# Two blocks of a retrieval layer taken densely, with the projections of the second half in fewer steps

## The chip, the cores and the metric

The kernel runs on one core of one Trainium2 chip. The metric is the time of one execution on the device in microseconds, here the median of three runs. A profile of one more execution stands beside it.

## The reference, cut to what matters

One decoder layer over 1024 tokens of width 1024, in float32: a token-mixing sublayer (a combined projection, a recurrent branch, a gated branch, an output projection, a layer norm) and then a retrieval over 16384 experts, eight heads, sixteen experts of each head and token:

```python
q = (xt @ wq).reshape(t, PEER_HEADS, 2, D_HALF)
scores = jnp.einsum('thpd,hpnd->thpn', q, sub_keys)
s1, i1 = lax.top_k(scores[:, :, 0], TOPK)
s2, i2 = lax.top_k(scores[:, :, 1], TOPK)
cand_s = s1[..., :, None] + s2[..., None, :]      # 16 x 16 pairs
top_s, pos = lax.top_k(cand_s, TOPK)              # idx = i1 * 128 + i2 of the pairs taken
gate = jax.nn.softmax(top_s, axis=-1)
h = jnp.einsum('thkd,td->thk', u_tab[idx], xb)
out = jnp.einsum('thk,thkd->td', jax.nn.gelu(h) * gate, v_tab[idx])
x = layer_norm(ALPHA * x + out)
```

Each token so needs 128 rows of 4 KB of `u_tab` and as many of `v_tab`.

## The kernel before, in words

The program is written by hand, one instruction stream for each engine, with semaphores between them. The 1024 tokens are two halves of 512, and eight blocks of 128. The first half goes through the token mixing alone (to about 360 us); from then on the retrieval of the blocks runs, and the token mixing of the second half is laid between its steps.

**The retrieval.** For a block and a head (64 pairs), `select` on VectorE picks the sixteen pairs of keys and writes `ids`; POOL copies them to `id_now` and issues indirect DMAs, each of 128 rows of 4 KB: eight rows' worth of u into the ring `u_area`, eight of v into `v_rows`. A head is two such half-heads (c = 0, 1). VectorE's `dots` multiplies each u tile with the block's tokens and sums (L1273); ScalarE takes the gelu of the eight sums (L546); VectorE's `diagonals` multiplies with the gates (`wact`, L1280) and makes eight diagonal matrices (L1286), one half-head later; TensorE's `head` adds `diag @ v` to two PSUM banks, two matmuls of 128x512 for each expert, each in two records of the profile (L888). A slot of a ring is gathered again when its dot or its matmul is done (L363). `finish` normalises a block at its end.

**The second half's token mixing.** TensorE, ScalarE and VectorE each call `phase(s)` once a half-head, with the same step s. On TensorE the phase stands ahead of the half-head's matmuls; on VectorE it stands after the dots and the `wact` of the half-head before, and ahead of `select` and the next dots. The half-heads 16 to 47 carry the eight channel tiles, four steps each (`a2_step`); 48 to 55 the output projection (`a3`); from 56 on `a4`, 18 steps: step s is the projection of query tile s (16 records of 512 columns) and the scores of tile s-1 (8 records of 128 columns) on TensorE, the copy of tile s-1 to SBUF on ScalarE, and `top_keys(s-2)` on VectorE, which waits for `sc_mm`. Weights come by SP into `w_area` slots (L261, L326, L333, L342).

Of the kernel before, what the change touches and what calls it, by code (L numbers as in the profile page):

```python
# [37 lines left out]
ALU = mybir.AluOpType  # L38
ACT = mybir.ActivationFunctionType
# [19 lines left out]
NG = NBLK * HEADS  # L59
RING = 8  # L60
LEAD = 1
# [27 lines left out]
A1_FROM = 2 * HEADS - len(A1_STEPS)  # L89
assert max(A4_FIRST_MM[A1_FROM - 1]) == QT  # L90


def build(nc, x, x_t, w_mix, w_gb, w_v, w_out, w_q, ws_t, bs, chan_d, ln_d, peer_u, peer_v, x1_d, out):
    with ExitStack() as ctx:
# [12 lines left out]
        def part(name, shape, offset):  # L107
# [5 lines left out]
                    for i, n in enumerate(("high", "low"))] for j in range(5)]  # L113
        w_area = sb("w_area", [P, 4 * QW + GBW])
# [12 lines left out]

        ws = sb("ws", [P, CT, P])
        bs_b = sb("bs_b", [P, CT, P])
        ln_gb = sb("ln_gb", [P, 2, D])  # L130
        ln2_gb = sb("ln2_gb", [P, 2, D])
        chan = sb("chan", [P, NCHAN, CT])
        xa = sb("xa", [P, CONV - 1 + HALF])
        halo = sb("halo", [P, CT, CONV - 1])
        h_last = sb("h_last", [P, CT])
        xc, gg, rr, ii, aa, a2, gu, s_a, s_b = (
            sb(n, [P, HALF]) for n in ("xc", "gg", "rr", "ii", "aa", "a2", "gu", "s_a", "s_b"))
        v_st = sb("v_st", [P, BPH, P])
# [6 lines left out]
        top_v = sb("top_v", [P, NG, 2, TOPK])  # L145
        top_i = sb("top_i", [P, NG, 2, TOPK], U16)
        ids = sb("ids", [P, NG, TOPK], U16)
        gates = sb("gates", [P, NG * TOPK])
# [13 lines left out]
        wact = sb("wact", [P, RING])  # L162
# [48 lines left out]
        fin_var, fin_std, fin = sem("fin_var"), sem("fin_std"), sem("fin")  # L211
        stored = sem("stored")
# [11 lines left out]
        def first_block_of(h, t):  # L224

            return 1 if h == 0 and tile_of(h, t) < 2 else 0

# [116 lines left out]


        @block.gpsimd
        def _(eng):
            eng.memset(ident[:, :], 0.0)
            eng.iota(iota[:, :], pattern=[[1, TOPK]], base=0, channel_multiplier=0)
            eng.drain()  # L350
            eng.affine_select(out=ident[:, :], in_=ident[:, :], compare_op=ALU.not_equal, fill=1.0,
# [8 lines left out]
            def gather(ring, landed, table, used, par, g, c, s):  # L360

                wait_alone(eng, used, g * (2 * RING) + (c * RING + s + 1))
                eng.indirect_dma_start(ring[s], None, table, bass.IndirectOffsetOnAxis(  # L363
                    ap=id_now[:, par, c * RING + s:c * RING + s + 1], axis=0)).then_inc(landed[s], 16)

            def gather_u(par, g, c):
                for s in range(RING):
                    gather(u_ring, u_in, peer_u, u_used, par, g, c, s)

            def gather_v(par, g, c):  # L370
                for s in range(RING):
                    gather(v_ring, v_in, peer_v, v_used, par, g, c, s)

            def head(par, g, first=False):
                wait_alone(eng, ids_ready, g + 1)
                eng.tensor_copy(id_now[:, par, :], ids[:, bass.ds(g, 1), :].rearrange(  # L376
                    "p a k -> p (a k)")).then_inc(id_copied, 1)

                wait_alone(eng, id_copied, g + 1)
                gather_u(par, g, 0)  # L380
                if first:
                    gather_v(par, g, 0)
                    gather_u(par, g, 1)
                else:
                    gather_v(1 - par, g - 1, 1)
                    gather_u(par, g, 1)
                    gather_v(par, g, 0)

            eng.wait_ge(o_mm, 2 * BPH)
            head(0, 0, first=True)  # L390
            head(1, 1)
            with eng.Fori(1, NG // 2) as gg2:
                head(0, gg2 * 2)
                head(1, gg2 * 2 + 1)
# [1055 lines left out]
```

## Time and profile before

| | us |
|---|---|
| median of three runs | 3354.55 (3352.9 to 3363.01) |
| span of the profiled execution | 3360.6 |
| TensorE busy (matmuls) | 2932.9 |
| VectorE busy | 2398.5 |
| ScalarE busy | 588.5 |
| POOL busy | 2222.9 |
| moved by DMA | 1181.25 MB, 351 GB/s over the span |

Busy time is the union of an engine's instructions. Matmuls are pipelined, so a busy TensorE is not one at its peak. The profile gives for a stretch the clock that TensorE was granted, as a share of 2.4 GHz, and the busy share of the 16 DMA engines. "idle before" names what an instruction waited for.

### The profile page before, as it was taken

Reading aid. Unit: us, or ns where it says so; the run is one execution under the profiler, and the core shown is the slowest. Engines: PE = TensorE matmul, PEld = TensorE weight load, DVE = VectorE, ACT = ScalarE, POOL = GpSimd, SP = SyncE. Lnnn points to the kernel's source line nnn. Section 1 sums busy time; section 2 is a strip of 40 time slices with the busy share of each in tenths; the row PEclk is TensorE's granted clock in tenths of the full one; section 3 lists DMA queues with packets and bytes.
Section 4 is the critical chain, followed back from the end, with each engine's and each line's share of the span. In section 5 each row is a group of like instructions: output and inputs, shape, how many; then the busy total and the mean of one; then the engine's idle time right before and its main releaser. Section 6 shows DMA issues by size and latency. Waiting matters only on the chain.

```text
span 3360.6 us, 34011 instructions
## 1 busy us (share of the span) xinstructions
PE 2932.9 (87%) x7424; PEld 1424.7 (42%) x7424; DVE 2398.5 (71%) x5988; ACT 588.5 (18%) x797; POOL 2222.9 (66%) x2120
## 2 busy tenths in 40 slices
PE   8999799998999999998979899877777777777777
PEld 7887444443444444443434444332333333333233
DVE  5555688867677767776777888867766766776764
ACT  4764101101222221111010111001110111111110
POOL 0000467777777777777677777777777777777775
PEclk9999899999999999999989999988988888888888
DMA  5223699999999999999999999999999999999997
GB/s 193 90 84 124 241 334 391 386 385 351 367 392 390 395 365 380 394 384 394 330 411 393 399 382 400 368 375 389 396 394 381 398 389 380 399 393 383 379 385 296
DMA packets 323022, 1181.25 MB, mean 351 GB/s; under 512 B 35840, under 2 KB 35840, under 8 KB 322944
## 3 DMA queue, kind: packets, MB, share of 16 engines
q0 software_dynamic: 294912, 1073.87, 83.2%
q1 hardware_dynamic: 25872, 98.62, 7.8%
q10 hardware_dynamic: 2160, 7.87, 0.6%
q8 instruction: 31, 0.51, 0.1%
q14 instruction: 47, 0.39, 0.0%
HBM read 1171.82 MB, written 8.39 MB: 351 GB/s over the span
## 4 chain that ended last, share of the span: by engine, by line
PE 62%; DMA 11%; DVE 9%; issue 7%; POOL 6%; DVEq 3%; ACT 1%; POOLq 0%; ACTq 0%; SPq 0%
PE ps L888 37%; PE ps L682 12%; DMA u_area<-peer_u_dram,id_now 11%; PE ps L691 6%; DVE u_area L1273 4%; POOL u_area L363 4%; PE ps L785 3%; DVEq L1279 2%; POOL v_rows L363 2%; PE ps L706 1%; DVE diag L1286 1%; PE ps L751 1%; PE ps L824 0%; PE ps L823 0%; PE ps L866 0%
## 5 line engine op out<-in xcount | busy, mean ns | idle before, releaser
L888 PE MATMUL ps<-v_rows,diag 128*128 128x512 f32 x4096 | 1926.6, 631 | 378.6 <-DVE diag L1286 378.5
L1273 DVE CUSTOM_DVE_ANT_0 u_area<-u_area,x_now 128x1024 f32<-128x1024 f32 x1024 | 1234.5, 1225 | 441.5 <-DMA u_area<-peer_u_dram,id_now 413.6
L888 PEld LDWEIGHTS ps<-v_rows,diag 128*128 128x128 f32 x4096 | 823.4, 203 | 1457.3 <-issue 1064.2
L363 POOL DMA_INDIRECT v_rows<-peer_v_dram,id_now x1024 | 1140.6, 1114 | 387.4 <-issue 275.6
L363 POOL DMA_INDIRECT u_area<-peer_u_dram,id_now x1024 | 1065.0, 1040 | 356.9 <-issue 256.4
L546 ACT ACT_TABLE_LOAD x98 | 125.7, 1283 | 1159.9 <-DVE hdot L1273 1147.3
L682 PE MATMUL ps<-x_area,w_area 128*128 128x512 f32 x640 | 279.9, 592 | 0.0
L1286 DVE TENSOR_SCALAR diag<-ident,wact 128x128 f32<-128x128 f32 x1024 | 220.9, 308 | 36.4 <-PE ps L888 20.3
L376 POOL CAST id_now<-ids 128x16 uint32 (+1 forms) x64 | 15.4, 241 | 349.1 <-DVE ids L1254 348.9
L682 PE MATMUL ps<-v_area,w_area 128*128 128x512 f32 (+1 forms) x512 | 221.4, 585 | 0.0
L682 PEld LDWEIGHTS ps<-x_area,w_area 128*128 128x128 f32 x640 | 121.0, 190 | 149.2 <-issue 149.2
L682 PEld LDWEIGHTS ps<-v_area,w_area 128*128 128x128 f32 x512 | 96.9, 190 | 116.9 <-issue 113.2
L691 PE MATMUL ps<-x_high,w_high 128*128 128x512 f32 x320 | 128.6, 402 | 0.0
L691 PE MATMUL ps<-x_high,w_low 128*128 128x512 f32 x320 | 124.7, 390 | 0.0
L691 PE MATMUL ps<-x_low,w_high 128*128 128x512 f32 x320 | 124.6, 389 | 0.0
L542 ACT ACT_TABLE_LOAD x56 | 71.8, 1283 | 281.8 <-DVE less L1238 281.6
L1082 DVE TENSOR_TENSOR w_low<-w_area,w_high 128x1024 fp32r<-128x1024 f32 x56 | 67.4, 1222 | 67.4 <-ACT w_high L419 67.1
L546 ACT ACTIVATE hact<-hdot 128x8 f32<-128x8 f32 x128 | 26.7, 209 | 501.1 <-DVE hdot L1273 500.0
L1273 DVE DVE_READ_ACCUMULATOR2_ANT hdot<- 128x1 f32 x1024 | 84.0, 82 | 0.0
L419 ACT ACTIVATE w_high<-w_area 128x1024 fp32r<-128x1024 f32 x56 | 58.9, 1053 | 42.2 <-PE ps L751 18.7
L691 PEld LDWEIGHTS ps<-x_low,w_high 128*128 128x128 f32 x320 | 60.1, 188 | 14.0 <-issue 1.9
L691 PEld LDWEIGHTS ps<-x_high,w_high 128*128 128x128 f32 x320 | 60.1, 188 | 13.8 <-issue 1.9
(165 smaller groups left out, 1895.5 us busy)
## 6 DMA issues: line engine op xcount, KB each, us to landing
w_area<-w_mix_dram SPq DMA_DIRECT2D x64, 512.0 KB, 6.6
w_area<-w_q_dram SPq DMA_DIRECT2D x32, 576.0 KB, 7.1
u_area<-peer_u_dram,id_now POOLq DMA_INDIRECT x1024, 6.6
v_rows<-peer_v_dram,id_now POOLq DMA_INDIRECT x1024, 6.5
w_area<-w_gb_dram SPq DMA_DIRECT2D x16, 640.0 KB, 5.7
w_area<-w_v_dram SPq DMA_DIRECT2D x16, 512.0 KB, 8.8
w_area<-w_out_dram SPq DMA_DIRECT2D x16, 512.0 KB, 8.2
ln_gb<-ln_dram SPq DMA_DIRECT2D x10, 512.0 KB, 12.5
```

Source lines behind the costliest of these rows:

```text
L363: eng.indirect_dma_start(ring[s], None, table, bass.IndirectOffsetOnAxis(ap=id_now[:, par, c * RING + s:c * RING + s + 1], axis=0)).then_i ...
L419: eng.activation(w_parts[j][0][:, :], w_slot[j][:, 0:TILE], ACT.Copy).then_inc(w_high, 1)
L542: eng.activation(expo[:, :], less[:, :], ACT.Exp).then_inc(exp_done, 1)
L546: eng.activation(hact[:, c, :], hdot[:, c, :], ACT.Gelu_apprx_tanh).then_inc(gelu_done, 1)
L682: mm = eng.matmul(ps[:, bank, lo:], w[:, k, :], rhs[:, k, lo:], start=(k == 0), stop=(k == KT - 1))
L691: mm = eng.matmul(ps[:, bank, :], w_parts[j][a][:, k * P:(k + 1) * P], x_parts[b][:, k, :], start=(k == 0 and a + b == 0), stop=(k == KT - ...
L785: mm = eng.matmul(ps[:, bank, :], lhs(k, b), wrow(k), start=(k == 0), stop=(k == KT - 1))
L888: mm = eng.matmul(ps[:, j, :], diag[:, s, :], v_ring[s][:, j * HALF:(j + 1) * HALF], start=False, stop=False, skip_group_check=True)
L1082: eng.tensor_tensor(w_parts[j][1][:, :], w_slot[j][:, 0:TILE], w_parts[j][0][:, :].bitcast(F32), ALU.subtract).then_inc(w_split, 1)
L1273: eng.tensor_tensor_reduce(u_ring[s], u_ring[s], x1_now[:, :], 1.0, 0.0, ALU.mult, ALU.add, hdot[:, c, s:s + 1]).then_inc(u_used, 1)
L1279: eng.drain()
L1286: eng.tensor_scalar(diag[:, s, :], ident[:, :], wact[:, s:s + 1], None, ALU.mult).then_inc(diag_ready, 1)
```

## The change

The half-heads are now numbered H = 0 to 95 for blocks 0 to 5 (`NH = 96`), and every engine's loop is written out over H.

- Blocks 6 and 7 are no longer gathered. All 16384 experts are taken for their 256 tokens in 128 tiles of 128 experts: `dense_u` (eight matmuls of 128x128 by 256 columns) makes the dot products, ScalarE their gelu, VectorE (`tile_gates`) multiplies with a gate that is zero for the experts a token didn't pick, `dense_v` (four matmuls of 512 columns) adds up. The u and v tiles come by SP, four buffers each.
- The gates of these tiles are made before: `pick` for the sixteen (block, head) pairs at H = 51 to 65, then 32 `spread`s at H = 67 to 72, which turn a token's picks into a 128x128 matrix (two one-hot factors, made on VectorE and ScalarE, multiplied on TensorE, copied out by ScalarE), written to DRAM in eight stages of 2 MB and read back by SP.
- The channel tiles of the second half take three half-heads each (H = 16 to 40), the output projection seven (41 to 47), the 18 steps of `a4` twelve (48 to 59), two and one in turn.
- The diagonals are made by ScalarE. From H = 72 on VectorE adds up the experts itself (`combine`), TensorE is left to the dense tiles.
- `moments` and `finish` of a block come in the next block's half-heads 6 and 7, not at its end.

```diff
+NGB = 6
+NH = 2 * NG
+A2_AT, A2_SPAN = 2 * HEADS, 3
+A3_AT = A2_AT + A2_SPAN * CT + 1
+A4_AT = A3_AT + 7
+A4_LATER = {A4_AT + 2 * (t // 3) + (t % 3) // 2: [u for u in range(A4_STEPS) if 2 * (u // 3) + (u % 3) // 2 == 2 * (t // 3) + (t % 3) // 2]
+            for t in range(A4_STEPS)}
+PICKS = {51: (0,), 53: (1,), 55: (2,), 57: (3,), 59: (4,), 60: (5, 6), 61: (7, 8), 62: (9, 10),
+         63: (11, 12), 64: (13, 14), 65: (15,)}
+SPREADS = {67: range(0, 6), 68: range(6, 12), 69: range(12, 18), 70: range(18, 24), 71: range(24, 29),
+           72: range(29, 32)}
+DENSE_AT = 73
...
+            for k in range(NSTAGE):
+                eng.wait_ge(spread_ev, (k + 1) * STAGE // SPREAD)
+                eng.dma_start(g_d[k], stage[k % 2][:, :, :]).then_inc(g_written[k % 2], 16)
+            eng.wait_ge(spread_mm, NSPREAD)
+            for i in range(NKEY):
+                if i >= 4:
+                    eng.wait_ge(du_mm, i - 3)
+                eng.dma_start(du[i % 4][:, :, :].rearrange("p k n -> p (k n)"), u_t[i]).then_inc(du_in[i % 4], 16)
+                if i == 0:
+                    for k in range(2):
+                        eng.wait_ge(g_written[k], 16 * NSTAGE // 2)
...
+                if i % 4 == 0:
+                    if i >= 8:
+                        eng.wait_ge(da_ready, i - 4)
+                    eng.dma_start(dgt[i // 4 % 2].rearrange("p k a t -> p k (a t)"),
+                                  g_d[:, :, i:i + 4, :].rearrange("k p a t -> p k (a t)")
+                                  ).then_inc(dgt_in[i // 4 % 2], 16)
+                if i >= 4:
+                    eng.wait_ge(dv_mm, i - 3)
+                eng.dma_start(dv[i % 4][:, :], peer_v[i * P:(i + 1) * P, :]).then_inc(dv_in[i % 4], 16)
...
+            def diagonals(H):
...
+                    eng.activation(diag[:, s, :], ident[:, :], ACT.Copy, scale=wact[:, H % 2, s:s + 1]
+                                   ).then_inc(diag_ready, 1)
...
+                for k in range(SPREAD):
+                    eng.activation(right[q % 2][:, k, :], count[:, :], ACT.Square, scale=-1.0,
+                                   bias=by_pick[:, blk, 1, t + k:t + k + 1])
+                eng.drain()
+                eng.activation(right[q % 2][:, :, :], right[q % 2][:, :, :], ACT.Relu, scale=-1.0, bias=ones[:, :]
+                               ).then_inc(right_ready, 1)
...
+                eng.activation(stage[k % 2][:, :, t:t + SPREAD].rearrange("p a t -> p t a"),
+                               ps[:, bank:bank + 2, :].rearrange("p b (t a) -> p (b t) a", a=NKEY),
+                               ACT.Copy).then_inc(spread_ev, 1)
...
+            def dense_u(i):
+                eng.wait_ge(du_in[i % 4], 16 * (i // 4 + 1))
...
+                for k in range(KT):
+                    mm = eng.matmul(ps[:, TILE_BANKS[i % 4], 0:DT], du[i % 4][:, k, :],
+                                    x1t[:, k, HALF - DT:], start=(k == 0), stop=(k == KT - 1))
+                mm.then_inc(du_mm, 1)
+            def dense_v(i):
+                eng.wait_ge(dv_in[i % 4], 16 * (i // 4 + 1))
+                eng.wait_ge(da_ready, i + 1)
...
+            for H in range(NH):
+                b, p = divmod(H, 2 * HEADS)
+                if by_vector(H) == RING:
+                    break
+                phase(H)
+                if p == 0:
+                    seed(b)
+                beside = SPREADS.get(H + 1, ())
+                for s in range(by_vector(H), RING):
+                    combine(H, s)
+                    if s < len(beside):
+                        spread(beside[s])
+            eng.wait_ge(spread_ev, NSPREAD)
+            for i in range(NKEY + AHEAD):
+                if i < NKEY:
+                    dense_u(i)
...
+                if i >= AHEAD:
+                    dense_v(i - AHEAD)
...
+                for s in range(RING):
+                    dot(H, s)
+                    if behind is not None and s == 2:
+                        weights(behind)
+                    if behind is not None and s >= 3:
+                        combine(behind, s - 3)
+                    if s in TILE_SLOTS and TILE_SLOTS.index(s) < len(tiles):
+                        tile_gates(tiles[TILE_SLOTS.index(s)])
+                if H and behind is None:
+                    weights(H - 1)
...
+                phase(H)
```

## Rows read from the trace of the kernel before

**Rows 1.** Spans of the cores.

```profile
core 0: 3360.6 us, clock 0.933
```

**Rows 2.** Windows by stage: us, busy (instructions) of each engine, clock, DMA share, GB/s.

```profile
418.00:790.00 372.00, 353.22 (x880) 161.83 (x880) 298.45 (x969) 36.98 (x59) 274.93 (x247) 0.97 0.98 372
790.00:1558.00 768.00, 745.74 (x1768) 331.82 (x1768) 559.04 (x1256) 156.57 (x216) 568.74 (x528) 0.99 0.99 381
1558.00:1755.00 197.00, 178.35 (x420) 79.56 (x420) 139.41 (x313) 23.93 (x39) 137.81 (x129) 0.95 0.98 374
1755.00:2118.00 363.00, 343.66 (x859) 157.45 (x860) 303.63 (x974) 36.59 (x58) 279.89 (x263) 0.98 1.01 392
2118.00:3320.00 1202.00, 900.68 (x1814) 381.59 (x1812) 839.54 (x2013) 125.10 (x174) 915.32 (x909) 0.86 1.00 386
3320.00:3360.60 40.60, 30.39 (x64) 13.09 (x64) 12.80 (x31) 2.77 (x5) 9.59 (x11) 0.84 0.56 203
```

**Rows 3.** Timeline of VectorE, plain gathers: start, us, line, operands, idle before.

```profile
2416.72 1.22 DVE L1273 CUSTOM_DVE_ANT_0 u_area<-u_area,x_now 128x1024 f32<-128x1024 f32 x1 [6.98 <-DMA u_area<-peer_u_dram,id_now]
```

**Rows 4.** Timeline of TensorE, a channel tile of the second half.

```profile
1023.70 7.03 PE L682 MATMUL ps<-x_area,w_area 128*128 128x512 f32 x16
...
1052.88 1.05 PE L831 MATMUL ps<-ws,v_st 128*128 x8
...
1060.64 13.90 PE L888 MATMUL ps<-v_rows,diag 128*128 128x512 f32 x32
1075.17 13.99 PE L888 MATMUL ps<-v_rows,diag 128*128 128x512 f32 x32 [0.63 <-DVE diag L1286]
1089.00 11.32 PE L682 MATMUL ps<-x_area,w_area 128*128 128x512 f32 x26
```

**Rows 5.** Timeline of VectorE, query projection.

```profile
1868.63 0.89 DVE L1036 MAX8 top_v<-ps 128x8 f32<-128x128 f32 x4
...
1873.70 0.28 DVE L1047 FIND_INDEX8 top_i<-top_v,ii 128x8 uint16<-128x128 f32 x1
...
1874.56 0.29 DVE L1266 TENSOR_SCALAR gates<-expo,tot 128x16 f32<-128x16 f32 x1
...
1896.38 0.42 DVE L1226 TENSOR_TENSOR cand<-top_v 128x256 f32<-128x256 f32 x1
...
1902.28 1.22 DVE L1273 CUSTOM_DVE_ANT_0 u_area<-u_area,x_now 128x1024 f32<-128x1024 f32 x1
...
1912.22 0.17 DVE L1280 TENSOR_TENSOR wact<-hact,gates 128x8 f32<-128x8 f32 x1
```

**Rows 6.** Groups by form: xcount, busy us, mean ns, idle before.

```profile
L1082 DVE TENSOR_TENSOR w_low<-w_area,w_high 128x1024 fp32r<-128x1024 f32 x56 | 67.4, 1222 | 67.4 <-ACT w_high L419 67.1 <-issue 0.2
...
L419 ACT ACTIVATE w_high<-w_area 128x1024 fp32r<-128x1024 f32 x56 | 58.9, 1053 | 42.2 <-PE ps L751 18.7 <-PE ps L706 14.0 <-DMA w_area<-w_v_dram 9.5
...
L546 ACT ACTIVATE hact<-hdot 128x8 f32<-128x8 f32 x128 | 26.7, 209 | 501.1 <-DVE hdot L1273 500.0
...
L975 DVE SCALAR_TENSOR_TENSOR x_area<-x_area,mv,ln_gb 128x1024 f32<-128x1024 f32 x8 | 10.3, 1284 | 0.6
```

**Rows 7.** DMA issues of the whole span: xcount, KB each, median us to landing.

```profile
x_scratch<-x_area SPq DMA_DIRECT2D x2, 2048.0 KB, 16.7
```

**Rows 8.** SP's tile loads of 512 KB (L261) beside gathers, window 850 to 1560.

```profile
DMA to landing us min/median/max: 6.6/7.0/8.1
```

**Rows 9.** The same line with no gathers beside it, window 84 to 250.

```profile
DMA to landing us min/median/max: 3.2/4.8/7.6
```

**Rows 10.** Four loads of 576 KB (L333) issued 1674.9 to 1676.2, beside gathers.

```profile
L333 SPq DMA_DIRECT2D w_area<-w_q_dram x4: 328/432/433, 1674.9 to 1676.2; - x4
...
DMA to landing us min/median/max: 6.6/10.1/13.4
```

**Rows 11.** Timeline of VectorE, the old tail.

```profile
3352.49 1.29 DVE L1300 BATCH_NORM_STATS2 stats<-res 128x6 f32<-128x512 f32 x2 [8.69 <-ACT res L560]
...
3356.25 1.29 DVE L978 SCALAR_TENSOR_TENSOR res<-res,rstd,ln_gb 128x1024 f32<-128x1024 f32 x1
```

More of the change, by code:

```diff
@@ L674, in _ @@
+            final_std(NGB - 1)
+            store(NGB - 1, acc)
+            for k in range(DB):
+                dense_std(k)
+            eng.wait_ge(stored, 16 * NGB)
         @block.tensor
         def _(eng):
[L676 removed]
             eng.sem_inc(mix_mm, 1)
@@ L1327, in _ @@
             gate(0)
-            def head(g, phase=None, step=0, chosen=True, first=False):
-                dots(g, 0)
-                if not first:
-                    diagonals(g - 1, 1)
-                if phase is not None:
-                    phase(step)
-                if chosen:
-                    select(g + LEAD)
-                dots(g, 1)
-                diagonals(g, 0)
-                if phase is not None:
-                    phase(step + 1)
-                if chosen:
-                    gate(g + LEAD)
@@ new lines, in _ @@
+            for H in range(NH):
+                g, c = divmod(H, 2)
+                b, p = divmod(H, 2 * HEADS)
+                tiles = tiles_at(H)
+                behind = H - 1 if H and by_vector(H - 1) == RING else None
+                if p == 0 and 0 < b < BPH:
+                    take_block(b)
+                for s in range(RING):
+                    dot(H, s)
[7 more added lines that the diff above has]
+                    weights(H - 1)
+                if b and p == 1 and b < 5:
+                    add_combined(b - 1)
+                phase(H)
+                if behind is not None:
+                    for s in range(5, RING):
+                        combine(behind, s)
+                        if s - 2 < len(tiles):
+                            tile_gates(tiles[s - 2])
+                elif H:
+                    for s in range(by_vector(H - 1)):
+                        combine(H - 1, s)
+                if H == 80:
+                    add_combined(4)
+                if b and p == 6:
+                    moments(halves_of(res), fin_var)
+                if b and p == 7:
+                    finish(b - 1, res)
+                if c == 0 and g + 1 < NG:
+                    select(g + 1)
+                if c == 1 and g + 1 < NG:
+                    gate(g + 1)
@@ L1404 @@
+            weights(NH - 1)
+            for s in range(RING):
+                combine(NH - 1, s)
+            moments(halves_of(acc), fin_var)
+            finish(NGB - 1, acc)
+            eng.wait_ge(dv_mm, NKEY)
+            for k in range(DB):
+                finish_dense(k)
 def kernel(**inputs):
```

655 lines of the change are left out of this document (399 added, 256 removed).

## Prediction

> **What bounds the kernel now.** The span is 3360.6 us [rows 1]. I read the table of stages first [rows 2], then single stretches of the timelines. I count half-heads (one head, eight of its sixteen experts; 8 gathers of u rows, 8 dot products, 8 gathers of v rows, 8 sums on TensorE). H runs from 0 to 127; VectorE's phase of H begins where it starts the small product `wact` after the dots of H, and the windows of [rows 2] are cut there: 418 to 790 holds the phases of H = 1 to 15, 790 to 1558 the channel tiles of the second half (32 half-heads, 24.0 us each), 1558 to 1755 its output projection (8, 24.6), 1755 to 2118 its query projection (16, 22.7), 2118 to 3320 nothing but gathers (55 in 1202 us, 21.9 each). In all of them the DMA engines are busy 0.98 to 1.01 of the time, at 372 to 392 GB/s. In the last stretch nothing else is near its limit: VectorE 840 of 1202 us, TensorE 901 at a granted clock of 0.86, and VectorE's first dot waits 6.98 us for a gather [rows 3]. Bytes bound it there. In the channel tiles TensorE is busy 746 of 768 us at a clock of 0.99: there it is a second bound beside the DMA. So the kernel has two prices: about 22 us for a half-head of gathers, and TensorE's time where projections lie beside them.
>
> **The gain that is meant.** Blocks 6 and 7 drop 32 half-heads: 32 x 21.9 = 700 us; 32 x 16 gathers of 128 rows of 4 KB are 268 MB. In their place come 128 dense tiles (0.52 MB of u and 0.52 MB of v each, 134 MB), 17 MB of gates written and 17 MB read. 100 MB fewer at 386 GB/s would be 260 us, if bytes were all that counts.
>
> **Start to the phase of H = 16.** The same phases on the same engines, VectorE 1.9 us lighter per half-head, ScalarE heavier; DMA-bound [rows 2]. Nothing: 790 us (within 10).
>
> **Channel tiles in 3 half-heads instead of 4.** TensorE runs back to back: a projection of 16 records takes 6.9 us (7.03 with the tail), the 32 records of one half-head of sums 13.9, two of these following each other at 14.5 and 13.8 us [rows 4]. The projections of a tile stay; one group of sums goes, 14.2 us of 96.0. Waits between the engines keep their phases (`xa_ev`, `mix_ev` one half-head apart as before), and VectorE has 559 of 768 us only. 8 x (96.0 - 14.2) = 654. The end of a block (`finish`) no longer stands between two blocks but six half-heads later; two such joints are in the 768 us, and I take 14 us off. 640 us for 24 half-heads (H 16 to 39).
>
> **Output projection.** 8 steps then, 7 with one plain half-head now, for H 40 to 47: 197 us as before [rows 2].
>
> **Query projection, 18 steps in 12 half-heads.** Here a wait is added. A step s is project(s) and scores(s-1) on TensorE, top_keys(s-2) on VectorE. With one step a phase, VectorE reads scores of the phase before. With two (H = 50, 52, 54, 56, 58), its second top_keys needs scores that TensorE makes in the same phase, and in TensorE's order that phase stands behind the sums of H-1, which start only after VectorE's dots of H. From the end of those dots: 1 us to the first diagonal (an estimate; it is on ScalarE now), 13.9 sums, 6.9 project, 1.0 scores; then VectorE: top_keys 5.4 (1868.63 to the end of the row at 1873.70), select 5.9, eight dots 9.9 [rows 4, 5]. That is 44 us where 29 would do. Queued behind the waiting VectorE are select (the next indices) and all dots, so POOL's rings fill up and DMA idles. The odd half-head: top_keys 5.4, one pick 5.9, gate 0.9, dots 9.9, weights: 23. A pair is 67, five pairs 335; H = 48, 49 have no such wait (TensorE 29 + 22 = 51); 7 for the end of block 2. 393 us, against 12 x 22.7 = 272 for as many half-heads before. Lower bound, were the scores in time: 318.
>
> **Picks** (top 16 of blocks 6 and 7 on VectorE, `select`'s operations, 5.9 us each [rows 5]): two per half-head at H = 60 to 64: 9.9 dots + 11.8 + 3.4 (half of select and gate) + 0.4 = 25.5, above the DMA's 22: 128 us. H = 65 and 66: 2 x 21.9 = 44.
>
> **Spreads** (H 67 to 72, up to six each). VectorE: two products of 128x1024, nearest row 1.22 us [rows 6], 2.6 with the drain. ScalarE: eight Squares of 128x128, a Relu and a copy of 1024 columns. No row has 128 columns: 8 columns take 0.21, 1024 take 1.05 [rows 6], so 0.2 to 0.3 each; I take 0.2, as a chain overlaps by 0.1. The copy writes at a stride: 0.95 if that costs nothing, 2 if it halves the rate. Together 3.7 us (3.7 to 5.6). TensorE: 16 records of 128 columns, 2.1 us, from eight in 1.05 [rows 4]. VectorE is held by a spread two back: ScalarE is ready 5.5 us after the dots, then every 3.7 us, so the sixth left side is done at 21; then gate or select, then dots: 33 and 38 us in turn, 29 for the five of H = 71. H 67 to 71: 172 us (172 to 220).
>
> Sum to the end of the phase of H = 71: 790 + 640 + 197 + 393 + 128 + 44 + 172 = 2364. The kernel before is there at 2118 [rows 2]. The same gathers, 246 us later: this eats the 260.
>
> **Into the dense stretch.** SP issues du(0), then waits for the last gate stage (2 MB written; the only like row is 16.7 us [rows 7]) and holds du(1), the gates and dv behind that. Spreads end 15 us on, 18 for the write, 15 for seven loads of 0.5 MB: the first `dense_v` 48 us after that, at 2412. VectorE stands at the first tile's gates meanwhile, and with it the gathers.
>
> **A dense tile.** TensorE: 8 x 2 records of 256 columns and 4 x 2 of 512. A 512-column record costs 0.43 (13.9 / 32), so the tile 16 x 0.215 + 8 x 0.43 = 6.9 us; if weight loads showed, up to 7.3. DMA: gathers of 23 half-heads 193 MB, tiles 134, gates 17, so 2.7 MB per tile, 6.9 us at 390 GB/s. VectorE per half-head (5.6 tiles): dots 9.9, eight sums at 1.28 + 0.1 (128x1024 with three operands, L975 [rows 6]), gates 5.6 x 0.45, select and gate 3.4: 28 us of 39; covered. ScalarE less still. So engines and bytes both say 6.9. But SP issues in order: dv(i-1) waits for `dense_v` of i-5, and du(i) stands behind it; TensorE wants du(i) one tile later. A load of 512 KB beside gathers lands after 6.6 to 8.1 us [rows 8], alone after 3.2 at the least [rows 9]; four issued in a row within 1.3 us took 6.6 to 13.4, so they land 2.7 us apart [rows 10]. du(i) is the second of a pair: 6.6 + 2.7 = 9.3 us if gathers fill the queue, 3.2 + 1.3 + 0.4 = 4.9 if they don't; every fourth has a gate load in front of it. With landing L above 6.9 a tile takes (L + 6.9) / 2, as the wait reaches over two tiles. Bounds 6.9 and 8.3; gathers want half of the queue nearly always, so I take 7.6.
>
> What each DMA engine gives a ring when several have work is stated by the Trainium skill ("DMA: Bandwidth & Descriptors", Queues, rings and completion order): it goes round the rings packet by packet. The four loads in a row, 576 KB in 2.7 us or 218 GB/s beside full gathers, agree with a share of half. By the same page's Specifications 512 B, the run length of the gate loads, is just enough for line rate, and by that a gate load delays no more than another load; no row here shows one.
>
> **End.** 3.4 for the first `dense_v`, 124 tiles x 7.6 = 942, 10 for the last three `dense_v`, then two normalisations of the kind that took 3352.49 to 3357.5 in the old tail (5 us each [rows 11]) and half a dozen for the store and the first wait, less what overlaps: 18 (14 to 24). 2412 + 3 + 942 + 10 + 18 = 3385 against 3360.6 [rows 1]. The median of the runs is 6 us below the profiled span, so 3379 us, 0.7% slower than 3354.55.
>
> **Rivals.**
> *Dense tiles at TensorE's floor.* If loads land within a tile (gathers come in bursts and leave gaps), a tile is 6.9: 87 us less, 3292 us. For it: TensorE and DMA sums agree on 6.9, and a lone load took 3.2. Against: DMA would have to run at 390 GB/s with no prefetch deeper than a tile, and 6.6 is the least beside gathers. Decides at 7.4 us a tile: below that the change gains. Chance 0.25.
> *No wait for the scores.* If TensorE is ahead there, 75 us less: 3304. It needs the sums of H-1 to start before the dots of H end, which the program's order excludes; a smaller wait is possible. Chance 0.10.
> *Landing binds fully.* Tile 8.3: 3466 us. Chance 0.17.
> *ScalarE binds the spreads* (strided copy, Squares at 0.3): 48 us more, 3427. Chance 0.08.
> *As forecast*, 3330 to 3430: 0.40.
> That fewer bytes don't show at all is no rival: the tables are read once by plain loads.
>
> **Numbers.** Faster by over 0.3% (what a measurement can tell): the first two and a little of the forecast's lower end, 0.38. Within it 0.08, slower 0.54. Both signs hold much; the likeliest case alone spans 3330 to 3430. The range takes the floor's case in and most of the full landing: 3285 to 3475.
>
> **What would show it.** Windows cut at `wact`: 24 half-heads of channel tiles in 640; in the query projection pairs of 44 and 23 with VectorE's MAX8 released by TensorE after some 15 us; 25.5 in the picks; 33 and 38 in the spreads; TensorE's idle time ahead of `dense_u` put down to du's load, 0.7 us a tile; L near 8.5 for du. I am wrong if du lands within 7 us (faster), if MAX8 does not wait, or if VectorE, not the load, is what `dense_v` waits for.

## The result, and the profile after

The changed kernel takes 3514.06 us (median; 3507.28 to 3517.12) beside 3358.78 us (3352.9 to 3374.24) for the kernel before: a ratio of 1.0445 with a 95% interval of 1.0414 to 1.0477. It is 4.5% slower. 3379 us was forecast, 0.7% slower, and the range ended at 3475. The profiled execution's span is 3515.0 us, at a granted clock of 0.945; 3360.6 and 0.933 before [rows 1].

The first view is again the table of stages, cut at the `wact` product (columns as in [rows 2]: window, length, busy time and instructions of TensorE, its weight loads, VectorE, ScalarE and POOL, then clock, DMA share, GB/s). The kernel after:

```profile
418.80:784.30 365.50, 350.52 (x880) 160.69 (x880) 272.25 (x846) 73.11 (x180) 268.29 (x247) 0.98 0.99 377
784.30:1413.20 628.90, 617.63 (x1470) 276.65 (x1471) 388.47 (x776) 203.79 (x388) 431.37 (x390) 0.99 0.94 351
1413.20:1621.20 208.00, 189.20 (x459) 84.56 (x458) 132.45 (x261) 45.51 (x105) 148.75 (x138) 0.98 0.99 381
1621.20:2009.70 388.50, 305.44 (x772) 141.92 (x772) 261.08 (x912) 59.56 (x147) 223.02 (x198) 0.89 0.78 285
2009.70:2136.50 126.80, 83.52 (x164) 35.12 (x164) 115.66 (x290) 22.76 (x57) 98.25 (x86) 0.82 0.92 339
2136.50:2175.30 38.80, 30.52 (x70) 13.46 (x70) 31.70 (x71) 11.88 (x27) 30.57 (x28) 0.90 0.95 344
2175.30:2369.20 193.90, 138.35 (x624) 85.82 (x624) 134.31 (x191) 170.33 (x343) 89.55 (x85) 0.92 0.81 297
2369.20:2435.10 65.90, 44.11 (x152) 29.55 (x153) 27.89 (x48) 25.50 (x49) 25.05 (x27) 0.84 0.88 327
2435.10:3497.90 1062.80, 919.90 (x3009) 590.42 (x3008) 568.29 (x892) 83.28 (x181) 386.35 (x363) 0.95 0.84 313
3497.90:3515.00 17.10, 0.00 (x1) 0.00 (x0) 12.16 (x22) 0.61 (x3) 0.00 (x0) 0.64 0.23 92
```

Beside the steps of the prediction:

| stage | predicted | measured |
|---|---|---|
| start to the phase of H = 16 | 790 | 784.3 |
| channel tiles, H 16 to 39 | 640 | 628.9 |
| output projection, H 40 to 47 | 197 | 208.0 |
| query projection, H 48 to 59 | 393 | 388.5 |
| picks, H 60 to 64 | 128 | 126.8 |
| H 65 and 66 | 44 | 38.8 |
| spreads, H 67 to 71 | 172 | 193.9 |
| to the first `dense_v` | 48 | 65.9 |
| first to last `dense_v` | 955 | 1062.8 |
| to the end | 18 | 17.1 |

Up to 2369.2 us the sum was 5 us off (errors of both signs, up to 22 us in a stage, cancel in it). Of the 130 us by which the span exceeds the 3385 that were worked out for it, 18 lie between the spreads and the first `dense_v`, and 108 in the 128 dense tiles. There nothing is near its limit: TensorE 920 of 1063 us at a clock of 0.95, VectorE 568, DMA share 0.84 at 313 GB/s, where gathers alone ran at 386 [rows 2].

The waits of the window 2460 to 3460 (who, on which releaser: us in total, times, longest), and the loads of u and of the gates with their time from issue to landing, say what the tiles wait for:

```profile
PE ps L1100 <- DMA du<-u_t_dram: 137.8, 56, 10.1
...
DVE gg L1532 <- DMA x_next<-gate_scratch: 80.2, 9, 13.9
DVE gg L1532 <- DMA x_now<-gate_scratch: 55.6, 6, 14.4
```

```profile
L475 SPq DMA_DIRECT2D du<-u_t_dram x118: 328/432/1303, 2464.3 to 3457.7; - x118
...
DMA to landing us min/median/max: 4.1/7.4/17.8
```

```profile
L484 SPq DMA_DIRECT2D x_next<-gate_scratch x15: 377/433/667, 2464.9 to 3413.8; - x15
...
DMA to landing us min/median/max: 5.5/12.3/19.7
```

TensorE waits 138 us for du's landing; VectorE's waits for gates are longer each (9 us against 2.5), but it has slack. The timeline of TensorE shows single tiles (start, us, line, operands, idle before):

```profile
2549.73 5.41 PE L1100 MATMUL ps<-v_area,du 128*128 128x256 f32 x16 [2.58 <-DMA du<-u_t_dram]
...
2558.41 3.62 PE L1100 MATMUL ps<-v_area,du 128*128 128x256 f32 x16
...
2565.30 3.62 PE L1100 MATMUL ps<-v_area,du 128*128 128x256 f32 x16
...
2573.74 3.72 PE L1100 MATMUL ps<-v_area,du 128*128 128x256 f32 x16 [1.39 <-DMA du<-u_t_dram]
...
2588.91 6.66 PE L1100 MATMUL ps<-v_area,du 128*128 128x256 f32 x16 [8.01 <-DMA du<-u_t_dram]
```

With both loads there a tile is 6.89 us (2558.41 to 2565.30), TensorE's floor as forecast. Some tiles wait 1.4 us, some 8. And after the longer waits `dense_u` itself is slower: 5.41 us after 2.6 of waiting, 6.66 after 8, in place of 3.62. The windows of the slowest group and of one with no wait:

```profile
2588.90:2595.40 6.50, 6.50 (x16) 5.26 (x17) 0.00 (x0) 0.00 (x0) 0.41 (x1) 0.54 0.28 90
2558.40:2562.00 3.60, 3.60 (x18) 3.17 (x17) 2.72 (x4) 0.00 (x0) 2.19 (x2) 1.00 0.68 251
```

The granted clock after the 8 us of idleness is 0.54, nearly the level of 1.2 GHz; it is 1.00 in the group that followed other work.

### The profile page after: what moved, and what is told of

The parts are those of the page before. It is cut to its first block, busy times and chain, and to the rows that moved or that the text cites. A ratio compares the mean times of both kernels' runs of the same rounds, so it can differ in the third digit from the quotient of the medians.

```text
span 3515.0 us, 32791 instructions
## 1 busy us (share of the span) xinstructions
PE 3061.0 (87%) x9218; PEld 1717.3 (49%) x9218; DVE 2190.3 (62%) x4743; ACT 904.4 (26%) x1719; POOL 1738.2 (49%) x1595
## 4 chain that ended last, share of the span: by engine, by line
PE 65%; DMA 13%; DVE 12%; ACT 3%; issue 2%; DVEq 2%; ACTq 1%; POOL 1%; SPq 0%; POOLq 0%
PE ps L1066 21%; PE ps L862 12%; DMA du<-u_t_dram 12%; PE ps L1100 10%; PE ps L1109 9%; PE ps L871 6%; DVE u_area L1538 5%; PE ps L965 3%; ACT right L743 1%; PE ps L886 1%; PE ps L931 1%; ACTq L745 1%; DMA u_area<-peer_u_dram,id_now 1%; DVEq L1546 1%; ACT right L746 1%
## 5 line engine op out<-in xcount | busy, mean ns | idle before, releaser
L528 POOL DMA_INDIRECT v_rows<-peer_v_dram,id_now x768 | 895.8, 1166 | 873.1 <-DVE acc L1563 427.3
L1066 PE MATMUL ps<-v_rows,diag 128*128 128x512 f32 x2304 | 1052.9, 614 | 196.8 <-ACT diag L710 191.1
L518 POOL DMA_INDIRECT u_area<-peer_u_dram,id_now x768 | 812.8, 1058 | 305.3 <-issue 208.4
L1066 PEld LDWEIGHTS ps<-v_rows,diag 128*128 128x128 f32 x2304 | 448.7, 198 | 756.1 <-issue 554.2
L1538 DVE CUSTOM_DVE_ANT_0 u_area<-u_area,x_now 128x1024 f32<-128x1024 f32 x512 | 603.1, 1223 | 115.5 <-DMA u_area<-peer_u_dram,id_now 108.7
L1100 PE MATMUL ps<-v_area,du 128*128 128x256 f32 x2048 | 509.4, 406 | 158.8 <-DMA du<-u_t_dram 158.5
L1100 PEld LDWEIGHTS ps<-v_area,du 128*128 128x128 f32 x2048 | 411.6, 204 | 300.5 <-DMA du<-u_t_dram 210.4
L1538 DVE CUSTOM_DVE_ANT_0 u_area<-u_area,x_area 128x1024 f32<-128x1024 f32 x256 | 306.6, 1221 | 9.7 <-DMA u_area<-peer_u_dram,id_now 4.7
L1563 DVE SCALAR_TENSOR_TENSOR acc<-v_rows,wact,acc 128x1024 f32<-128x1024 f32 x191 | 245.3, 1284 | 18.1 <-issue 0.6
L1109 PE MATMUL ps<-dv,gg 128*128 128x512 f32 x512 | 230.0, 592 | 0.0
## 6 DMA issues: line engine op xcount, KB each, us to landing
gate_scratch<-stage SPq DMA_DIRECT2D x8, 2048.0 KB, 10.3
```

The lines of the kernel that those rows point to most:

```text
L518: eng.indirect_dma_start(u_ring[s], None, peer_u, bass.IndirectOffsetOnAxis(ap=id_now[:, H // 2 % 2, k:k + 1], axis=0)).then_inc(u_in[s], 16)
L528: eng.indirect_dma_start(v_ring[s], None, peer_v, bass.IndirectOffsetOnAxis(ap=id_now[:, H // 2 % 2, k:k + 1], axis=0)).then_inc(v_in[s], 16)
L1066: mm = eng.matmul(ps[:, j, :], diag[:, s, :], v_ring[s][:, j * HALF:(j + 1) * HALF], start=False, stop=False, skip_group_check=True)
L1100: mm = eng.matmul(ps[:, TILE_BANKS[i % 4], 0:DT], du[i % 4][:, k, :], x1t[:, k, HALF - DT:], start=(k == 0), stop=(k == KT - 1))
L1109: mm = eng.matmul(ps[:, 2 + 2 * blk + j, :], da[i % 4][:, blk * P:(blk + 1) * P], dv[i % 4][:, j * HALF:(j + 1) * HALF], start=False, stop ...
L1538: eng.tensor_tensor_reduce(u_ring[s], u_ring[s], x1_of(block_of(H)), 1.0, 0.0, ALU.mult, ALU.add, hdot[:, H % 2, s:s + 1]).then_inc(u_used, 1)
```

## The experiments

Theory: du's landing sets the tile, since `du(i)` stands behind dv's wait in SP's order, and the scatter of the landings costs more than their mean. Rivals: DMA throughput, or VectorE. Each run below has its median, the ratio to the kernel before with its 95% interval, and lines of one profiled execution. The kernel before was timed again beside each group of runs, with medians from 3358.78 to 3370.8 us; so a difference of 10 us between kernels of different groups is not clear of noise by itself, and small ones are read from stages of the trace.

**dv issued three tiles behind du.** The wait of dv(i) on `dense_v` no longer stands ahead of du(i + 1):

```diff
+            BACK = 3
+
+            def load_dv(i):
+                if i >= 4:
+                    eng.wait_ge(dv_mm, i - 3)
+                eng.dma_start(dv[i % 4][:, :], peer_v[i * P:(i + 1) * P, :]).then_inc(dv_in[i % 4], 16)
+
...
-                if i >= 4:
-                    eng.wait_ge(dv_mm, i - 3)
-                eng.dma_start(dv[i % 4][:, :], peer_v[i * P:(i + 1) * P, :]).then_inc(dv_in[i % 4], 16)
+                if i >= BACK:
+                    load_dv(i - BACK)
+            for i in range(NKEY - BACK, NKEY):
+                load_dv(i)
```

> SP issues the dense v loads three tiles later in its own order, so that du(i) waits for dense_u of tile i-4 alone and has three tiles of lead instead of one. Theory (landing of du paces the dense stretch; profile of the changed kernel: 8.46 us a tile, du lands 8.25 us after its issue, TensorE needs 6.9): the wait for du goes, a tile takes about 7.2 us, 124 x 1.25 = 155 us less: 3360 us. Rival 1 (VectorE's gates, which wait 162 us for the gate loads, pace it): no change, 3514. Rival 2 (bytes: 2.7 MB a tile at the 355 GB/s or so that gathers and small loads allow together): stops at 7.6 us a tile, 3407.

Measured: 3322.71 us, ratio 0.9872 (0.9837 to 0.9907). One edit of SP's order takes 191 us and turns the change into a gain. The tiles run back to back, 6.89 us from one `dense_u` to the next:

```profile
2540.29 3.62 PE L1108 MATMUL ps<-v_area,du 128*128 128x256 f32 x16
...
2547.18 3.62 PE L1108 MATMUL ps<-v_area,du 128*128 128x256 f32 x16
```

The window 2460 to 3200 of this kernel, and then of the change as it was predicted:

```profile
2460.00:3200.00 740.00, 740.00 (x2579) 489.82 (x2578) 490.89 (x788) 75.05 (x160) 345.71 (x321) 1.00 1.02 393
```

```profile
2460.00:3200.00 740.00, 629.73 (x2075) 405.29 (x2073) 396.78 (x634) 60.49 (x129) 277.17 (x262) 0.95 0.86 319
```

The DMA moved 393 GB/s where it had moved 319, 23% more, and VectorE keeps up, so both rivals fall. More was gained than expected, as the tile came down to its floor of 6.89.

**Gate loads in runs of 4 KB**, from other places of the gates (so the output of blocks 6 and 7 is not the reference's):

```diff
-                    eng.dma_start(dgt[i // 4 % 2].rearrange("p k a t -> p k (a t)"),
-                                  g_d[:, :, i:i + 4, :].rearrange("k p a t -> p k (a t)")
+                    eng.dma_start(dgt[i // 4 % 2].rearrange("p k a t -> p (k a t)"),
+                                  g_d[i // 16, :, i % 16 * 8:i % 16 * 8 + 32, :].rearrange("p a t -> p (a t)")
```

> The 32 gate loads of the dense stretch read the same 0.5 MB each, but as one run of 4 KB per partition and not as eight of 512 B. The gates read are those of other experts, so the dense blocks' output is not the reference's; the work is the same. Theory (a ring that has 1024 small descriptors gives up a 4 KB turn to the gathers for each of them, so a gate load takes 12.6 us and the loads behind it wait): gate loads land in about 7 us, du's mean landing goes from 8.25 to some 7.3, a tile from 8.46 to 8.0: 60 us less, 3455 us. Rival (only the engine time of the small packets counts, 1024 x 29 ns against 128 x 160 ns per load over 16 engines): 32 x 0.6 = 18 us less, 3496. Rival (VectorE's 162 us of waits for gate loads are on the path): 3352.

Measured: 3449.23 us, 1.0246 (1.0208 to 1.0284), 65 us less. The issues of the window 2460 to 3200 (count, KB each, median us to landing), first after, then this run:

```profile
du<-u_t_dram SPq DMA_DIRECT2D x87, 512.0 KB, 7.6
x_next<-gate_scratch SPq DMA_DIRECT2D x11, 512.0 KB, 14.5
x_now<-gate_scratch SPq DMA_DIRECT2D x11, 512.0 KB, 10.9
```

```profile
du<-u_t_dram SPq DMA_DIRECT2D x93, 512.0 KB, 7.8
x_next<-gate_scratch SPq DMA_DIRECT2D x12, 512.0 KB, 8.5
x_now<-gate_scratch SPq DMA_DIRECT2D x12, 512.0 KB, 8.8
```

The same bytes land in 9 in place of 13 us. du's median hardly moves; the late ones go: the du that is issued behind a gate load (every fourth) landed in 9.9 us on the mean after, and in 7.7 in this run. So the tile got shorter, 7.90 for 8.46 us between issues, at the same median landing.

**Both.** The two edits together (output again not the reference's).

> Both edits: dense v loads issued three tiles later, gate loads in 4 KB runs (gates of other experts, so the dense blocks' output is not the reference's). Theory: the floor of a tile, TensorE's 6.9 us with little added: 7.0 x 124 = 868, 3335 us. If bytes bind at 390 GB/s: 6.9 a tile as well. If VectorE or the gathers pace the stretch: not below 3400.

Measured: 3317.23 us, 0.9849 (0.9814 to 0.9885), a tile of 6.887 us as with the first edit alone: once du has its slack, the gate loads cost the tiles nothing. The 5.5 us less than the first edit alone are not in the tiles. The way into them got shorter: from the issue of the last gate write to the first `dense_v` it is 34.9 us in place of 44.2.

**The same by another layout in DRAM**, so that the output stays the reference's: the load reads `g_d[i // 4]`, 4 KB a partition, and the eight stage writes are made in runs of 512 B.

```diff
-                eng.dma_start(g_d[k], stage[k % 2][:, :, :]).then_inc(g_written[k % 2], 16)
+                eng.dma_start(g_d[:, :, k * run:(k + 1) * run].rearrange("j p n -> p j n"),
+                              stage[k % 2][:, :, :].rearrange("p (j a) t -> p j (a t)", a=4)
+                              ).then_inc(g_written[k % 2], 16)
```

> The gates lie in DRAM so that a load of four tiles' gates reads one run of 4 KB in each partition, and the eight writes of 2 MB are made in runs of 512 B instead; the output stays the reference's. Theory (what a gate load costs is its many small packets, in line before du and dv on the same engines): the gate loads land in about 9 us in place of 12.6, a dense tile takes 7.9 us, and the time is that of the run with wide loads of other gates, 3450 us. Rival (small packets cost as much in the writes): the writes take far over 10 us to land, the two stage buffers come free late, the spreads take up to 60 us more, and the time is back at 3500 or above.

Measured: 3452.21 us, 1.0259 (1.0227 to 1.0292). A write's median landing rose from 10.3 to 12.3 us, and H 67 to 71 stayed at 194 us. The last write, the one that SP waits for, took 22.4 us to land where it had taken 10.1; but the loads behind it then landed sooner, and the first `dense_v` came 44.1 us after the issue of that write, where it had been 45.0. In all, the short runs in the writes cost nothing that shows.

**Gates loaded twice in all, not 32 times** (they are used again, so the output of blocks 6 and 7 is not the reference's):

```diff
-                if i % 4 == 0:
-                    if i >= 8:
-                        eng.wait_ge(da_ready, i - 4)
+                if i in (0, 4):
...
-                eng.wait_ge(dgt_in[i // 4 % 2], 16 * (i // 8 + 1))
+                eng.wait_ge(dgt_in[i // 4 % 2], 16)
```

> The gates of the dense tiles are loaded twice (tiles 0 to 7) in place of 32 times, and used again, so the output of blocks 6 and 7 is not the reference's. Theory (a dense tile follows the rule that dense_v of tile k ends at the later of the one before and the landing of du, plus TensorE's 6.9 to 7.2 us; with a mean landing of 8.05 us and a scatter of 3.2 us it gives 8.0 to 8.2, with the mean alone 7.5): without gate loads in the line du lands in 7.1 us on the mean with a scatter of about 1.5 us, and a tile takes 7.4 to 7.5 us: 3514 - 124 x 1.0 = 3390 us, the 3385 that was predicted. Rival (the pairs of du and dv behind gathers are late by themselves): the tile stays at 7.9 as with wide gate loads, 3450 us.

Measured: 3444.98 us, 1.0244 (1.0213 to 1.0275); a tile takes 7.82 us. The rival was right: without gate loads the middle 80% of the du loads still land in 4.2 to 9.8 us (4.4 to 14.3 with them). Gate loads are 0.64 of the 1.57 us that a tile takes above its floor; the other 0.93 is there without them. What is left beside du then is dv and the gathers, and no run takes either away.

**dv issued one tile later**, `BACK = 1` in the first edit.

> SP issues dv one tile later than du of the same number, not three, so du(i) waits for dense_v of tile i - 6 in place of i - 5; nothing else differs. Theory (the same rule reaching over three tiles instead of two): with the landings as measured the rule gives 7.1 to 7.3 us a tile in place of 8.46, so 3514 - 124 x 1.25 = 3359 us. Rival (it is DMA throughput with gathers that sets 8.46, and the three tiles of slack only helped since the queue was kept full): 7.9 or more, 3445 us.

Measured: 3371.71 us, 1.0024 (1.0007 to 1.0041), 142 us less than the change; a tile takes 7.26 us, in the 7.1 to 7.3 that the rule gave. The window shows a DMA that works harder than in the change (372 GB/s for 319), where the rival had it exhausted:

```profile
2460.00:3200.00 740.00, 715.78 (x2449) 471.51 (x2448) 466.60 (x744) 69.66 (x150) 329.39 (x304) 0.98 0.98 372
```

One tile of slack brings 1.20 of the 1.57 us, though du now lands in 9.9 us on the mean, 1.7 later than after. Landing time as such is not what a tile pays.

**VectorE's second `top_keys` one half-head later** (H = 50, 52 to 58), by when TensorE has had time for its scores:

```diff
+A4_KEYS = {h: [u for u in us] for h, us in A4_LATER.items()}
+for _h in range(A4_AT + 2, A4_AT + 12, 2):
+    A4_KEYS[_h + 1].insert(0, A4_KEYS[_h].pop())
...
-                for t in A4_LATER.get(H, ()):
+                for t in A4_KEYS.get(H, ()):
```

> VectorE alone moves the second top_keys of the half-heads 50, 52, 54, 56, 58 into the next half-head, where its scores exist. Theory (MAX8 waits for scores that TensorE makes behind the sums of the same phase): the 147 us of MAX8's wait go, the even half-heads fall from 43 to 50 us to some 24, the odd ones rise from 22 to 28: five pairs from 68 to 52, 80 us less: 3434 us, all of it between H = 50 and 59. Rival (TensorE, not VectorE, is what these half-heads take: 30 and 22 us): pairs of 66 stay, 3514. Rival (gain given back in the dense stretch): 3514 with the later phases starting 80 us earlier and lasting longer.

Measured: 3444.63 us, 1.0226 (1.0186 to 1.0265), 69 us less. The group of the first MAX8 on scores, window 1621 to 2010, after and in this run, then this run's window of the twelve half-heads:

```profile
L1252 DVE MAX8 top_v<-ps 128x8 f32<-128x128 f32 x64 | 14.3, 285 | 107.7 <-PE ps L1046 106.5 <-issue 0.5
```

```profile
L1255 DVE MAX8 top_v<-ps 128x8 f32<-128x128 f32 x64 | 14.3, 285 | 33.3 <-PE ps L1049 32.1 <-issue 0.4
```

```profile
1624.00:1940.10 316.10, 297.04 (x772) 138.91 (x772) 262.96 (x916) 59.55 (x147) 225.54 (x202) 0.98 0.95 355
```

316 for 388 us, beside the 318 that the prediction named as the stage with its scores in time. All of it reaches the end: after the spreads a fixed number of tiles follows.

**ScalarE's copy of a spread without its stride** (gates land in wrong places, so the output of blocks 6 and 7 is not the reference's):

```diff
-                eng.activation(stage[k % 2][:, :, t:t + SPREAD].rearrange("p a t -> p t a"),
+                eng.activation(stage[k % 2][:, t * 4:(t + SPREAD) * 4, :].rearrange("p a t -> p (a t)").rearrange(
+                    "p (t a) -> p t a", a=NKEY),
```

> ScalarE's copy of a spread writes its 1024 columns one behind the other in place of at a stride, so gates land in wrong places and the output of blocks 6 and 7 is not the reference's; the amount of work stays. Theory (ScalarE's copy of 1.95 us binds the spreads): a copy takes 1.05 us, each of the 32 spreads is up to 0.9 us shorter, the phases of H = 67 to 71 take about 194 - 25 = 169 us in place of 194, and the time is 3514 - 25 = 3489 us. Rival (the chain VectorE to ScalarE to TensorE with its two-deep buffers binds, the copy only fills a gap): the copy is shorter, the phases stay within 5 us, 3514 us. A second rival, that the copy's time has nothing to do with the stride: it stays at 1.95 us.

Measured: 3507.96 us, 1.0429 (1.0397 to 1.0461). The 6 us less are not clear of noise (the change has 1.0414 to 1.0477), but the stage shows it: H 67 to 71 took 183.9 in place of 193.9 us. The copy's group, window 2170 to 2420, after and in this run:

```profile
L756 ACT ACTIVATE stage<-ps 128x1024 f32<-128x1024 f32 x32 | 62.5, 1952 | 0.7 <-PE ps L1089 0.7
```

```profile
L756 ACT ACTIVATE stage<-ps 128x1024 f32<-128x1024 f32 x32 | 32.2, 1005 | 1.8 <-PE ps L1090 1.7
```

The stride nearly doubles the copy, 0.95 us more each, and ScalarE's gain of 23 us in that stage (170.3 to 147.0 busy) gives 10 in its length. So neither side was right in full: ScalarE binds for part of the stage.

**Three mends together**: dv three behind, the gate layout, the later `top_keys`. The output is the reference's.

> Three mends at once: dv issued three tiles behind du, the gate layout with wide reads, and VectorE's second top_keys one half-head later. The output stays the reference's. Theory (du's landing and the wait for the scores are independent: one sits in the dense stretch, the other before it): 3322 - 70 = 3252 us with the layout adding nothing, as the tile is at TensorE's 6.89 us already. Rival (what is gained in the query projection is given back, since the gathers left for the dense stretch are the same and TensorE's tiles set its end): not that, as the number of tiles after the spreads stays; it could only be given back if the writes of gates in small runs hold the spreads, then 3300 us.

Measured: 3247.95 us, ratio 0.9655 (0.9626 to 0.9685), 3.4% faster than the kernel before and 266 us below the change. From the first to past the last `dense_v`:

```profile
2359.70:3227.50 867.80, 867.80 (x3009) 571.32 (x3007) 568.02 (x894) 83.28 (x181) 390.79 (x363) 1.00 0.98 383
```

TensorE never pauses, at full clock, and DMA stands at 0.98. The two limits meet, so more slack for loads has nothing left to give there.

**SP's wait for the written gates behind du(2)** instead of du(0), in that kernel:

> As the run before, and SP waits for the written gates only after it has issued du of tiles 0 to 2, not after tile 0. Theory (the start of the dense stretch waits for du(1) behind the last gate write): the first dense_v starts some 10 us earlier and the time is 10 us less than that of the run before. Rival (the gates themselves are late: written last, read back after that, multiplied by VectorE): TensorE does its first three dense_u earlier but the first dense_v waits for the gates all the same, no change within 4 us.

Measured: 3252.17 us, 0.9666 (0.9637 to 0.9696): no gain. SP's queue behind the last gate write and TensorE's first `dense_u`, in the kernel with the three mends:

```profile
2316.77 0.36 SPq L474 DMA_DIRECT2D gate_scratch<-stage  x1
2317.18 19.38 SPq L488 DMA_DIRECT2D du<-u_t_dram  x1
...
2339.97 1.38 SPq L488 DMA_DIRECT2D du<-u_t_dram  x3
```

```profile
2340.94 12.02 PE L1114 MATMUL ps<-v_area,du 128*128 128x256 f32 x48 [17.61 <-DMA du<-u_t_dram]
```

And in this run:

```profile
2320.43 18.55 SPq L488 DMA_DIRECT2D du<-u_t_dram  x3
```

```profile
2344.02 13.43 PE L1115 MATMUL ps<-v_area,du 128*128 128x256 f32 x48 [17.47 <-DMA du<-u_t_dram]
```

The SP row of this run is three issues in a row: du(0) at 2320.43, again 0.4 us behind the write, and du(1) and du(2) from 2337.77 on. In both kernels du(0) landed some 23.5 us after its issue; in the change, behind the write in long runs, it had landed in 12.3. Its issue alone kept SP for 19.4 us in the kernel with three mends and 17.2 in this one, where it took 0.69 in the change; what differs in the write is that it is made in runs of 512 B. So du(1) could not go out at once: it went 17.8 us after the write's issue, in place of 23.2. And TensorE did not wait for it in either kernel: from du(0)'s landing it has 19 to 20 us of its own work (48 records, the seeding of the sums, one more `dense_u`) up to the first `dense_v`. The edit moved loads that nothing waited for. Whether it would help with the writes of the change, where TensorE does wait for du(1), was not tried.

## Why the prediction was wrong, point by point

**What bounds the kernel, and the stages up to the picks: right.** Channel tiles, output projection, query projection, picks, H 65 and 66 came to 1391 us where 1402 were forecast, single terms within 11; why the output projection took 208 and not 197 was not tried. The wait for the scores is there as described: in the phases cut at `wact` the even half-heads of the query projection took 43 to 50 us, the odd ones 22 to 25 (44 and 23 forecast). VectorE after, in one even half-head:

```profile
1739.57 0.17 DVE L1547 TENSOR_TENSOR wact<-hact,gates 128x8 f32<-128x8 f32 x1
...
1762.92 0.89 DVE L1252 MAX8 top_v<-ps 128x8 f32<-128x128 f32 x4 [16.13 <-PE ps L1046]
...
1783.67 0.17 DVE L1547 TENSOR_TENSOR wact<-hact,gates 128x8 f32<-128x8 f32 x1
```

16.1 us for the second MAX8, "some 15" forecast, and 44.1 us for the half-head. Moving it gave 69 us alone; beside the other mends it is 69 as well (3317.23 to 3247.95, both with gate loads in runs of 4 KB, though not by the same layout). 75 was forecast.

**Spreads: the size was off, 194 for 172 us**, within the bounds of 172 to 220. "0.95 if that costs nothing, 2 if it halves the rate": it does, 1.95 us. And a Square of 128 columns took 0.39 us by its group's mean (2.4 for eight in a row, so 0.30 each), where 0.2 was taken. The five phases took 36, 42, 37, 44 and 35 us, where 33, 38, 33, 38 and 29 were forecast. With the flat copy 10 of the 22 us went; how the other 12 divide between the Squares and the hand-overs was not tried.

**Into the dense stretch: 66 for 48 us.** The spreads ended 21 us on (15 forecast), the last write was waited for 10 us (18 forecast), and then came 35 where 15 for "seven loads" stood. SP's queue and TensorE after:

```profile
2390.14 0.32 SPq L470 DMA_DIRECT2D gate_scratch<-stage  x1
...
2400.27 0.37 SPq L484 DMA_DIRECT2D x_next<-gate_scratch  x1
...
2401.31 1.33 SPq L475 DMA_DIRECT2D du<-u_t_dram  x1
```

```profile
2402.90 5.79 PE L1100 MATMUL ps<-v_area,du 128*128 128x256 f32 x16 [6.21 <-DMA du<-u_t_dram]
2418.36 10.06 PE L1100 MATMUL ps<-v_area,du 128*128 128x256 f32 x32 [9.66 <-DMA du<-u_t_dram]
2428.25 3.60 PE L1161 MATMUL ps<-x_area,ident_a 128*128 128x512 f32 x8
2431.69 3.62 PE L1100 MATMUL ps<-v_area,du 128*128 128x256 f32 x16
2435.14 3.60 PE L1109 MATMUL ps<-dv,gg 128*128 128x512 f32 x8
```

du(1) landed 17 us after its issue, behind gates and dv, and from there three `dense_u` and the seeding of the sums (L1161), 16.8 us of TensorE's own work, still stood ahead of the first `dense_v`. Of the 16.8 the slow start is a part: the two `dense_u` of the second row took 10.06 us, not 7.2. The prediction counted the loads and left that work out.

**The step that failed: the dense tile, 7.6 forecast, 8.46 measured.** The place was right: engines and bytes both allow 6.9 (the first edit reached it), SP's order puts du behind dv's wait, the wait reaches over two tiles. So was the mean landing: 8.1 us over tiles 13 to 122, "near 8.5" forecast (with luck in it, see the gate loads). What failed is "With landing L above 6.9 a tile takes (L + 6.9) / 2", with one L for all loads. `dense_v` of a tile ends at the later of two times, the end of the one before and the end of the second before plus du's landing, plus 6.89 us. I put the 110 measured landings into that rule, with 0.44 us from the end of `dense_v` to the issue and from the landing to TensorE's start:

| | us a tile |
|---|---|
| every landing at its mean | 7.69 |
| the landings as they are (standard deviation 3.2) | 8.16 |
| and `dense_u` 0.3 us longer, as on average after waits | 8.38 |
| measured | 8.46 |

A landing below the mean gives nothing back where TensorE is at its floor already, and one above it costs: by the rule the scatter is worth 0.47 us. The next 0.22 is the clock after waits, which the prediction did not think of. TensorE's idle time ahead of `dense_u` is 1.1 us a tile, 0.7 was forecast. The rule is not fitted to one run. With each run's own landings and its own `dense_u` (3.78, 3.79, 3.74 us) it gives 7.84 for the wide gate loads, 7.78 with two gate loads and, reaching over three tiles, 7.25 for `BACK = 1`; measured were 7.90, 7.82 and 7.26. It explains a time and doesn't forecast it, as it is fed with each kernel's own landings, and these move with every edit. The loads of [rows 10] scatter too, 6.6 to 13.4 us: the row for this was there, and only its middle was used. The rivals "floor" and "landing binds fully" (8.3) bracketed a constant landing, so the range ended below what happened.

**Gate loads: a second term, put at nothing.** By the prediction "a gate load delays no more than another load; no row here shows one". They landed in 12.6 us on the mean, and in 8.9 with runs of 4 KB. With those, where they do delay no more than another load, the tile takes 7.90 us and the kernel 3449.23. So 0.56 of the 0.86 us between 7.6 and 8.46 is theirs. They raise du's mean landing (tiles 13 to 122) from 7.4 to 8.1 us and its standard deviation from 2.1 to 3.2. There lies the luck in the mean: 8.5 was forecast for loads that delay each other like any others, and these land in 7.4. With a constant 7.4 the prediction's rule, the 0.44 us added, gives a tile of 7.4, and 7.90 was measured: the constant landing and the clock are too low by 0.5 us here too. In the window 2460 to 3200 the DMA queue that carries du, dv and gates (packets, MB, share of 16 engines' time), first with dv three behind, then with wide gate loads as well:

```profile
q1 hardware_dynamic: 59247, 127.66, 45.7%
```

```profile
q1 hardware_dynamic: 34968, 127.31, 43.6%
```

24,279 packets more, the same bytes, and 2.1% more of the engines' time; worked out from these two lines, a packet of 512 B takes 0.03 us and one of 4 KB 0.15. By the Trainium skill ("DMA: Bandwidth & Descriptors", Specifications) 512 B is just enough for line rate; the trace agrees only in part: 4 KB in eight packets take some 0.22 us of an engine, in place of 0.15. The landing is another matter. A gate load is 1024 packets of 512 B, 64 for each engine, against 8 of 4 KB. The same page of the Trainium skill (Queues, rings and completion order) has the engine go round the rings packet by packet, a packet being some 9 to 17 descriptors (I take the profile's packets for these). An estimate by that: where both rings give as many descriptors a turn, 64 short ones go past together with 64 of 4 KB of the gathers, 0.17 us each at 386 GB/s and 0.03 for their own, some 13 us. That is near the measured 12.6, but it is no confirmation: for a load of 8 by 4 KB the same working gives under 3 us, and 8.9 was measured, so that the short runs should cost 10 us and cost 3.7. That many short packets land later is measured; by what rule they take their turns, no run here shows.

**Rivals.** "Dense tiles at TensorE's floor" did not happen in the change and did once du had slack (3322.71 us), and with 7.26 us a tile `BACK = 1` lies 0.2% above the kernel before: the tile from which the change gains was put at 7.4. "No wait for the scores" was rightly given little. "ScalarE binds the spreads" had its condition met (the copy took 1.95 us, a Square 0.30), and 22 of its 48 us came. "Landing binds fully" came nearest, with a tile of 8.3 and 3466 us, and still lies below what was measured, since it too has one landing for all.

## What to carry to other kernels

Where one queue's order puts a load behind another buffer's wait, cost it with the scatter of landings, not the mean: put the measured landings through the recurrence of the wait, and ask first for one more tile of slack, since that is an edit of the order and needs no memory. Here it decided between 4.5% slower and 1.3% faster. A step of two units a phase whose consumer waits for the same phase's producer costs a full turn of the engine between them; let the consumer lag by one. Of packets that share engines with a stream of large ones, count the number per engine, not the bytes alone (12.6 against 8.9 us for the same 512 KB), and give a term that no row shows a range of its own.

## What was not expected of the hardware

- After 8 us without work TensorE's next 16 records took 6.66 us at a granted clock of 0.54, in place of 3.62 at 1.00; after 2.6 us of waiting 16 took 5.41, after 1.4 they took 3.72. A wait for a load is paid a second time when it is long.
- ScalarE's copy of 128x1024 from PSUM with a strided write took 1.95 us, with a flat one 1.00.
- A deeper queue raised the landings of all loads (du 8.25 us on the mean after, 9.9 with one tile more of slack) and shortened the kernel by 142 us.
- Behind a write of 2 MB in runs of 512 B, the issue of the next load kept SP for 17.2 to 19.4 us (three runs), and the load landed after some 23 us; behind the same write in long runs 0.69 and 12.3 us.
